# A two-layer decoder trunk on eight cores: eight output units dealt over eleven slots of the last stretch, and 36 state copies given to GpSimd

**Profile.** The page is one execution under the profiler, slowest core; times in us unless marked ns, Lnnn a source line. Parts: engine busy times, 40 slices in busy tenths (PEclk is TensorE's granted clock), DMA queues, the critical chain, the costliest instruction groups (busy, mean ns, idle before and its releaser), DMA issues.

```text
span 861.1 us, 14918 instructions; the slowest of 8 cores (851.4 to 861.1 us)
## 1 busy us (share of the span) xinstructions
PE 779.5 (91%) x4708; PEld 456.3 (53%) x4708; DVE 577.4 (67%) x891; ACT 479.2 (56%) x743; POOL 361.0 (42%) x321
## 2 busy tenths in 40 slices
PE   2999999898998999899998999999998999996882
PEld 1444468443444576556443477466544468762452
DVE  1376552467677874657798875456799776569977
ACT  4333421563878753464865774536667665268852
POOL 4005441103666543014574645103555755125672
PEclk8999999999999999999999999999999999999997
DMA  9999999998779799788979689897979883700004
GB/s 169 187 157 154 198 154 188 168 160 122 105 141 181 108 176 173 152 144 117 131 144 219 100 148 194 142 190 110 153 106 218 122 186 43 107 1 0 1 25 172
DMA packets 100013, 117.70 MB, mean 137 GB/s; under 512 B 2400, under 2 KB 94432, under 8 KB 99936
## 3 DMA queue, kind: packets, MB, share of 16 engines
q0 software_dynamic: 78816, 79.43, 67.0%
q1 hardware_dynamic: 21120, 37.30, 14.0%
HBM read 181.48 MB, written 14.68 MB: 228 GB/s over the span
## 4 chain that ended last, share of the span: by engine, by line
PE 45%; DVE 20%; DMA 11%; issue 11%; ACT 8%; POOL 3%; DVEq 1%; ACTq 0%; SPq 0%; POOLq 0%
PE ps L910 11%; PE ps L957 7%; PE ps L877 7%; PE ps L888 6%; PE ps L927 5%; PE ps L935 4%; DVE THI L1499 4%; DVE XC L1441 4%; DMA x<-xa 4%; DMA vw<-a_pk 3%; DMA stg<-a_pk 3%; DVE GU L1399 3%; PE ps L862 2%; DVE TH L1395 2%; DMA xa<-x 2%
## 5 line engine op out<-in xcount | busy, mean ns | idle before, releaser
L888 PE MATMUL ps<-hTA,stg 128*128 128x512 bf16 x1024 | 234.5, 383 | 9.7 <-DVE TH L1395 7.2
L888 PEld LDWEIGHTS ps<-hTA,stg 128*128 128x128 bf16 x1024 | 99.1, 99 | 127.1 <-issue 17.5
L783 POOL TENSOR_TENSOR vn<-TH,GU 128x512 bf16<-128x512 f32 x64 | 86.1, 1346 | 130.3 <-DVE TH L1406 130.3
L1441 DVE SCALAR_TENSOR_TENSOR XC<-ps,par_sb,XC 128x511 f32<-128x511 f32 x144 | 107.8, 749 | 15.5 <-DVE XC L1433 0.5
L910 PE MATMUL ps<-stg,vn 128*128 128x256 bf16 x1024 | 115.6, 272 | 2.1 <-POOL vn L783 2.1
L910 PEld LDWEIGHTS ps<-stg,vn 128*128 128x128 bf16 x1024 | 99.8, 98 | 16.1 <-issue 2.5
L927 PE MATMUL ps<-hTB,winB 128*128 128x512 bf16 x384 | 90.7, 379 | 7.9 <-DVE XC L1441 6.0
L935 PE MATMUL ps<-hTB,winB 128*128 128x512 bf16 x384 | 90.7, 388 | 2.0 <-DVE TG L1468 1.7
L693 POOL DMA_DIRECT2D stg<-a_pk x56 | 52.1, 933 | 75.9 <-PE ps L877 37.4
L798 POOL TENSOR_TENSOR AQ<-AT 128x512 f32<-128x512 f32 x42 | 48.7, 1176 | 75.9 <-ACT AT L1109 75.9
L1362 DVE BATCH_NORM_STATS2 stats<-vn 128x6 f32<-128x512 bf16 x64 | 42.6, 687 | 49.1 <-ACT vn L1134 49.0
(11 more groups left out here) (126 smaller groups left out, 1184.0 us busy)
## 6 DMA issues: line engine op xcount, KB each, us to landing
stg<-a_pk POOLq DMA_DIRECT2D x56, 1024.0 KB, 13.9
xa<-x SPq DMA_DIRECT2D x32, 512.0 KB, 9.3
stg<-b_out POOLq DMA_DIRECT2D x12, 768.0 KB, 12.4
x<-xa SPq DMA_DIRECT2D x12, 512.0 KB, 10.6
winB<-b_in POOLq DMA_DIRECT2D x4, 1536.0 KB, 38.4
out<-xa SPq DMA_DIRECT2D x12, 512.0 KB, 7.3
vw<-a_pk POOLq DMA_DIRECT2D x4, 1024.0 KB, 21.7
xs<-x SPq DMA_DIRECT2D x4, 512.0 KB, 8.7
```

The source lines that it names most:

```text
L783: e.tensor_tensor(out=vn[:, :, cc * 128:(cc + 1) * 128], in0=TH[cc % 2][:, :].rearrange("p (j t) -> p j t", j=4), in1=GU[cc % 2][:, :].rea ...
L888: ins = e.matmul(b[:, :], lhsT=wt[:, h, dk, n0:n0 + 128], rhs=hTA[:, dk, :], start=(dk == 0), stop=(dk == 7))
L1441: ins = e.scalar_tensor_tensor(out=xc_buf(m)[:, sh:512], in0=x_bank(m)[:, 0:512 - sh], scalar=par[:, P_CW + t * 12 + c:P_CW + t * 12 + c + 1],
```

**Starting point.**

| | us |
|---|---|
| median of 3 runs | 865.5 |
| lowest and highest | 865.08, 867.73 |
| the profiled execution's own time | 862.67 |
| its span on the slowest core (core 5), first to last instruction | 861.1 |
| spans of the eight cores | 851.4 to 861.1 |

**Reference program.**

```python
h = rms_norm(x, norm_w[0])                        # layer A
u, v, g = split(h @ a_w_in, 3)                    # 3 x 2048 wide
v = layer_norm(gelu(v))
s = per 128-position chunk: w_causal[group] @ v + b_s
x = x + (gelu(u) * s * silu(g)) @ a_w_out

h = rms_norm(x, norm_w[1])                        # layer B
xb, g = split(h @ b_w_in, 2)                      # 2 x 1536 wide
xc = conv_b + sum_k conv_w[k] * xb shifted by 3-k # four taps
r = sigmoid(xc @ gate_a + ba);  i = sigmoid(xc @ gate_x + bx)   # per 128-wide head
a = exp(-8 * r * softplus(-lam))
hseq[t] = a[t] * hseq[t-1] + sqrt(1 - a[t]**2) * i * xc
x = x + (hseq * silu(g)) @ b_w_out
out = rms_norm(x, norm_f_w)
```

**Change tried.** The tables of the last stretch are changed:

- Block 2's eight output units go from slots 161, 161, 162, 162, 163, 163, 163, 164 to slots 161, 162, 163, 164, 165, 167, 168, 171.
- Block 3's first parts go from slots 171, 172, 173 (three), 174, 175 (two) to 173 (two), 174 (two), 175 (three), 176.
- Block 2's final squares go from 171 and three in 172 to 168, two in 171 and 172; its means and power from 173 to 174; its final scales from 174, 176, 176, 178 to 174, 177, 178, 179.
- Block 3's first norm squares go from 156, 157 to 157, 158; the scales from 158, 159, 160, 161 to two in 158 and two in 161. Transposes and means stay.
- The `LAG` list names delays that stood as numbers; its values are the old ones.
- The copy of a scan's last column to `hstate` goes from VectorE (behind the scan) to GpSimd, into `y_product`, ahead of the y product; for the 36 tiles of blocks 0 to 2.

```diff
--- before.py
+++ after.py
@@ -81,23 +81,22 @@
                     else x_slot(m | 1) + pair, m) for m in range(NB))
 
 
+LAG = (0, 1, 1, 3, 1, 4, 5, 2, 3, 3, 4, 6)
 X_AT = tile_slots(0, 0)
-XCB_AT = tile_slots(0, single=1)
-RI_AT = tile_slots(1, single=2)
-EXP_AT = tile_slots(1, pair=3)
-GB_AT = tile_slots(3, pair=3)
+XCB_AT = tile_slots(LAG[0], single=1)
+RI_AT = tile_slots(LAG[1], single=LAG[7])
+EXP_AT = tile_slots(LAG[2], pair=LAG[8])
+GB_AT = tile_slots(LAG[3], pair=LAG[9])
 
 ROOTS = 3
-SQ_AT = by_slot((x_slot(m + ROOTS - 1 - m % ROOTS) + 1 if m >= ALONE else x_slot(m | 1) + 3, m) for m in range(NB))
-SCAN_AT = tile_slots(4, pair=4)
-Y_AT = tile_slots(5, pair=6)
+SQ_AT = by_slot((x_slot(m + ROOTS - 1 - m % ROOTS) + LAG[4] if m >= ALONE else x_slot(m | 1) + LAG[8], m) for m in range(NB))
+SCAN_AT = tile_slots(LAG[5], pair=LAG[10])
+Y_AT = tile_slots(LAG[6], pair=LAG[11])
 G_END = x_slot(NB - 1) + 8
 
 
 OB_K = (9, 9, 11, 13, 14, 15, 15, 16)
-OB_LAST = (1, 1, 2, 2, 3, 3, 3, 4)
-
-
+OB_LAST = (1, 2, 3, 4, 5, 7, 8, 11)
 def ob_slot(tb, i):
     return SLOTS * (tb + 2) + (OB_K[i] if tb < 2 else OB_LAST[i])
 
@@ -106,12 +105,14 @@
 
 HALF = 5
 PARTS = (HALF, 9, 10, 11, 12)
-PART_AT = by_slot((TAIL + (10, 11, 12, 12, 12, 13, 14, 14)[i], i) for i in range(8))
-
-FSQ_AT = by_slot((ob_slot(tb, 7) + 2 + j // 2 if tb < 2 else TAIL + (10, 11, 11, 11)[j], (tb, j))
+PART_LAST = (12, 12, 13, 13, 14, 14, 14, 15)
+PART_AT = by_slot((TAIL + PART_LAST[i], i) for i in range(8))
+
+FINAL_LAST = ((7, 10, 10, 11), (13,), (13, 16, 17, 18))
+FSQ_AT = by_slot((ob_slot(tb, 7) + 2 + j // 2 if tb < 2 else TAIL + FINAL_LAST[0][j], (tb, j))
                  for tb in range(3) for j in range(4))
-FMS_AT = {ob_slot(tb, 7) + 4 if tb < 2 else TAIL + 12: tb for tb in range(3)}
-FSC_AT = by_slot((ob_slot(tb, 7) + 4 + j if tb < 2 else TAIL + (13, 15, 15, 17)[j], (tb, j))
+FMS_AT = {ob_slot(tb, 7) + 4 if tb < 2 else TAIL + FINAL_LAST[1][0]: tb for tb in range(3)}
+FSC_AT = by_slot((ob_slot(tb, 7) + 4 + j if tb < 2 else TAIL + FINAL_LAST[2][j], (tb, j))
                  for tb in range(3) for j in range(4))
 
 
@@ -124,13 +125,14 @@
 
 A_NORM = ((26, 29, 29, 29), (31, 31, 32, 32), (32, 33, 34, 35))
 B_NORM = ((-3, 0, 1, 1), (3, 3, 6, 6), (5, 6, 6, 6))
-NSQ_AT = norm_slots(A_NORM[0], B_NORM[0], (-4, -3, 0, 0))
-NSC_AT = norm_slots(A_NORM[1], B_NORM[1], (-2, -1, 0, 1))
-NT_AT = norm_slots(A_NORM[2], B_NORM[2], (0, 0, 1, 1))
+B_LAST = ((-3, -2, 0, 0), (-2, -2, 1, 1), (0, 0, 1, 1), (-3, 0))
+NSQ_AT = norm_slots(A_NORM[0], B_NORM[0], B_LAST[0])
+NSC_AT = norm_slots(A_NORM[1], B_NORM[1], B_LAST[1])
+NT_AT = norm_slots(A_NORM[2], B_NORM[2], B_LAST[2])
 
 NMS_AT = dict([(SLOTS * (tb + 1) + 1, ("B", tb, 0, 4)) for tb in range(3)]
               + [(SLOTS * (tb - 1) + 29, ("A", tb, 0, 4)) for tb in range(1, 4)]
-              + [(SLOTS * 4 - 3, ("B", 3, 0, 2)), (SLOTS * 4 + 0, ("B", 3, 2, 2))])
+              + [(SLOTS * 4 + B_LAST[3][0], ("B", 3, 0, 2)), (SLOTS * 4 + B_LAST[3][1], ("B", 3, 2, 2))])
 
 
 class Waits:
@@ -717,6 +719,9 @@
 
         def y_product(m):
             w.wait_ge(s_h, m + 1)
+            if m < ALONE:
+                e.tensor_copy(out=hstate[:, m % NCB:m % NCB + 1],
+                              in_=thi_buf(m)[:, 511:512]).then_inc(s_hs, 1)
             w.wait_ge(s_tgb, m + 1)
             if m < NCB:
 
@@ -1499,10 +1504,6 @@
                 e.tensor_tensor_scan(out=thi_buf(m)[:, :], data0=at_buf(m)[:, :], data1=thi_buf(m)[:, :],
                                      initial=hstate[:, m % NCB:m % NCB + 1], op0=ALU.mult,
                                      op1=ALU.add).then_inc(s_h, 1)
-                if m < ALONE:
-                    w.wait_ge(s_h, m + 1)
-                    e.tensor_copy(out=hstate[:, m % NCB:m % NCB + 1],
-                                  in_=thi_buf(m)[:, 511:512]).then_inc(s_hs, 1)
 
         def final_scales(g):
             for tb, j in FSC_AT.get(g, ()):

```

**After the run.** New time over old: 0.9879, so faster.

The changed kernel took 855.9 us (median of 4 runs, 852.7 to 857.9) where the kernel before, beside it, took 865.5 (median of 3, 865.1 to 867.7). A fourth run of the kernel before took 970.2 us, in a slower state that single runs here fall into now and then, and such runs are left out of every comparison. The ratio, by the means, is 0.9879, with a 95% interval of 0.9835 to 0.9922: 10.5 us, or 1.2%, faster. Forecast were 12.5 us and 853.0, with a range of 847 to 861. Timed once more, the same kernel had 0.9872 (0.9859 to 0.9886), 11.0 us. The profiled execution has a span of 851.2 us on core 6.

A forecast was written before the change was run, and what follows sets the result against it. The last stretch was taken as paced first by block 2's output units on TensorE, then by VectorE. Gains of 8.0 + 1.5 + 3.0 = 12.5 us took the profiled 862.67 to 850.2; with 2.8 for the median, 853.0, range 847 to 861.

The forecast's parts named there:

- Part 1: Start of the last stretch: with one unit ahead of the transposes, x tile 36 starts 1.7 us earlier, not 2.6.
- Part 2: Last stretch up to tile 40: units dealt between x tiles and gates, no bank stalls, taps of tile 40 8.6 us earlier.
- Part 3: Tiles 40 to 47: three additions of late units give back 0.6 us, leaving a gain of 8.0 at tile 47's taps.
- Part 4: End of the kernel: g tile 45's bank is free, scans 45 to 47 come 1.8 us earlier; gain 1.5, ends 0 and 1.8.
- Part 5: State copies in blocks 0 to 2: 4.0 us saved on VectorE, 1.0 taken back for GpSimd, net 3.0.
- The second term: GpSimd's copies in blocks 0 to 2: 1.0 us taken back where y products delay the next gating product.
- The small gain: End of the kernel: TensorE's waiting stays with two more first parts, copies bring nothing; 5.8 us gained, 859.7; chance 0.20.
- GpSimd's rival: Blocks 0 to 2: paired copies at 0.55 ahead of eleven gating products take back 12.1 us, giving 864; chance 0.09.
- The clock's rival: Slots 167, 168, 171: late units meet TensorE's low clock, 6.7 us lost in each, all three 20, giving 873; chance 0.06.

The follow-up runs named there:

- e4: Changed kernel with block 3's first parts back at their old slots (171, 172, three in 173, 174, two in 175); ratio to before 0.9884, stretch 120.76 us.
- e12: Changed kernel without any state copy, with block 2's mean and power one slot earlier, at 173; ratio to before 0.9854, last stretch 119.63 us.
- e2: Changed kernel with the state copies back behind the scan on VectorE; ratio to before 0.9881, last stretch 119.15 us, blocks 0 to 2 543.6.
- e6: Changed kernel without any state copy or the waits for it (blocks 1 to 3 start from zero); ratio to before 0.9873, last stretch 120.79 us.
- e1: Kernel before with only the 36 state copies moved to GpSimd, all tables as they were; ratio to before 0.9957, blocks 0 to 2 540.2 us.
- e9: Changed kernel with block 3's first parts one slot earlier (two each in 172 to 175); ratio to before 0.9881, last stretch 120.04 us.
- e8: Changed kernel with block 2's units at 161, 161, 162, 163, 164, 167, 168, 171; ratio to before 0.9905, last stretch 120.44 us.
- e11: Changed kernel with block 2's units one a slot in 161 to 168; ratio to before 0.9872, last stretch 120.66 us.

**Why the prediction was right, point by point, and where it was not.**

- **Part 1** said x tile 36 would come 1.7 us earlier; it came 1.1 earlier. The transposes ended where they were put, but all four VectorE copies then follow in a row (737.87, 2.49 us), where I had counted only the last.
- **Part 2** said tile 40 gains 8.6; it gained 7.9, short by the 0.6 of part 1 and little else. The walk from one x tile to the next held: units, x tiles and gates stand in the predicted order with no wait for a bank; unit, x tile and gate times are those used.
- **Part 3** said 0.6 would be given back, and 0.6 was. The three late units cost an addition each.
- **Part 4** said 1.5, scans 45 to 47 coming 1.8 earlier because the bank that g tile 45 waited for would be free. They come 0.9 earlier against tile 47's taps on this pair of cores (scan 45 12.8 after them, 13.7 before), and the end is 0.8 us shorter in the mean of the cores. The bank's wait did go, but most of this gain is not its work: with the wait back and the clock full, e4 ends like the changed kernel. What it is worth is the low clock that can follow it: in the kernel before on two of eight cores, 0.2 and 0.4 us of the end. The other 0.7 us came from GpSimd's power, which before took 2.01 us ahead of the products for scan 45. I had priced the move of the power as a loss only, up to 2.01; it takes 1.01 in its new place, nothing waits for it, and e12 puts it back ahead of those products and 0.8 us with it. So the step had the direction right and the wrong cause, and that its size was near is luck. Scan 44 did not move: it starts 7.8 us after tile 47's taps in both kernels, as the addition saved ahead of it became a wait of 0.75 us for GpSimd's product, and it now takes 1.91 us instead of 1.28.
- **Part 5** said 4.0 less 1.0. By e2, e6 and the others, VectorE's copies cost 4.3 and GpSimd's 1.9: the net is 2.4, not 3.0. TensorE's waits behind lines 1395 and 1441 fell by the predicted 4 us: in the mean of the cores they are 13.3 before, 9.3 in e1 and 13.3 in e2. The price of one copy was too low: I took 1.50 from scan to scan less a scan's duration, 1.28, but with no copy between them the second of two scans starts 1.18 after the first (the pair at 510.69 below), so a copy cost 0.3, not 0.22. Nine waits of two copies each would then be 5.8, so that 4.0 fits is partly luck. The second term was too small. GpSimd's copy takes 0.37 us in the mean and 0.18 in the median, where I took 0.3; the median is near VectorE's 0.15, not twice it. How much of that is on the path was missed more than its length.
- **The sum**: parts 1 to 4 were to give 9.5 and gave 8.3; part 5 was to give 3.0 and gave 2.4. 10.7 by the traces, 10.5 by the times. The gains of parts 2, 4 and 5 were each put too high, the total by 2.0.
- **The rivals.** The small gain rested on the bank's wait staying; it went, and e4 shows that even its staying need not lengthen the end. Its other half, that first and last parts are one queue of TensorE's, was tried in e9: that queue isn't what ends the kernel. GpSimd's rival was right in kind, with 1.9 us where it had 12.1. The clock's rival was right that the level falls behind late gaps, in this kernel too, and wrong that the late units meet it: on none of the eight cores of the changed kernel is one of its three late units slow, the slow products are those of g tiles. The Trainium skill ("TensorE: Matmul & The Clock Gate", Part 1) has idleness throttle the array and activity lift it again; the rows agree (2.03 us idle, then 3.25 for a g tile, then 3.15 for a unit, then 1.89). The cores of e8 and e11 with and without such a tile differ by 1.2 to 2.8 us, where a gap is left in the wrong slot.

**What to carry to other kernels.**

A block of work on one engine that makes another idle is worth dealing out over the slots where the first engine waits, but each piece brings its follow-up work along: count it in the slots where the other engine sets the pace. A wait that disappears with a change need not be what the change gains: 1.67 us of waiting for a bank, put back, cost nothing while the clock stayed up, and the gain beside it came from a 2 us operation that no longer stood ahead of the product a scan waits for. Runs in which the wait comes back without the rest, read core by core, tell them apart. Moving two first parts a slot later won 1.2 us, as their additions left the slots that VectorE paces, and shortening TensorE's queue at the end won nothing. For a tiny operation on a loaded engine, ask what it holds up there, not how long it takes: 36 copies of 0.15 us, 5.5 us of work, cost 4.3 us on VectorE, where each kept the next instruction back 0.3 us, and 1.9 on GpSimd.

**What the runs showed of the hardware.**

GpSimd and VectorE get in each other's way, and who comes first decides. In the changed kernel GpSimd's power starts with the scan and takes 1.01 us; without the copies it starts 0.07 us behind the scan's start and takes 2.02. This holds on all eight cores of all fourteen profiles (13 kernels, one of them twice): 1.01 us where the power starts with the scan or up to 0.22 us ahead, 2.00 to 2.02 where it starts 0.06 to 0.08 us behind, the kernel before among them. The final scale that waited for it in e6 took 2.21 instead of 1.26; a GpSimd product had begun 0.14 us ahead of it. GpSimd in the changed kernel, then GpSimd and VectorE without copies (e6):

```profile
820.92 1.01 POOL L717 TENSOR_TENSOR rstd<-ms,neg_half 128x4 f32<-128x4 f32 x1 [0.17 <-DVE ms L1311]
```
```profile
816.57 2.02 POOL L717 TENSOR_TENSOR rstd<-ms,neg_half 128x4 f32<-128x4 f32 x1 [0.17 <-DVE ms L1307]
818.56 1.26 POOL L731 TENSOR_TENSOR vn<-THI,TG 128x512 bf16<-128x512 f32 x1
```
```profile
816.50 1.28 DVE L1498 TENSOR_TENSOR_SCAN THI<-AT,hstate,THI 128x512 f32<-128x512 f32 x1
818.70 2.21 DVE L1314 SCALAR_TENSOR_TENSOR rt<-rt,rstd,nfw 128x1024 f32<-128x1024 f32 x1 [0.91 <-POOL rstd L717]
```

The same with the state copies: now that VectorE has no copy between two scans, the second scan follows at once, and GpSimd's copy of the first, 512.11, lasts until that scan is over, 1.01 us; the copy of the second takes 0.17. VectorE's pair of scans, then GpSimd's copies:

```profile
510.69 2.46 DVE L1504 TENSOR_TENSOR_SCAN THI<-AT,hstate,THI 128x512 f32<-128x512 f32 x2
```
```profile
512.11 1.01 POOL L723 COPY hstate<-THI 128x1 f32<-128x1 f32 x1 [4.23 <-DVE THI L1504]
...
514.31 0.17 POOL L723 COPY hstate<-THI 128x1 f32<-128x1 f32 x1
```

The Trainium skill ("GPSIMD Engine Reference", § 1 Specifications) states that the two engines share their SBUF interfaces, with contention when a VectorE instruction has two SBUF inputs, as the scan does. The rows agree, with the first comer undisturbed: scan 44, which began at 815.90 while GpSimd's square of 1.04 us was under way since 815.69, took 1.91.

```profile
815.69 1.04 POOL L803 TENSOR_TENSOR AQ<-AT 128x512 f32<-128x512 f32 x1
```
